# Identity matmuls into a spare bank around the first spread of a norm's factor, in four stages of a two-layer encoder

## The chip, the cores and the metric

One core of one Trainium2 chip runs the whole program in one launch. The metric is the device time of that launch in microseconds. The core has TensorE (PE in the rows, its weight loads PEld), VectorE (DVE), ScalarE (ACT), GpSimd (POOL) and SyncE (SP), which only issues transfers here. Each engine works through its own instructions in the order written and waits for the others through semaphores.

## The reference, cut to what matters

Two layers run over 1024 prompt frames and 8 streams of 16 frames, 1152 tokens together, with a model width of 1024. Every mixer and every feed-forward part is preceded and followed by an RMSNorm:

```
def rmsnorm(x, g):
    xf = x.astype(F32)
    xf = xf * lax.rsqrt(jnp.mean(xf * xf, axis=-1, keepdims=True) + EPS)
    return (xf * g.astype(F32)).astype(x.dtype)
...
    xp = xp + rmsnorm(mp, g[1])
    ...
    xp = xp + rmsnorm(swiglu(rmsnorm(xp, g[2]), *fw), g[3])
```

The change touches only work around this norm. Its extra products are used by nothing, so what is computed stays as it is.

## The kernel before, in words

Activations lie with the features on the partitions: a tensor is 8 tiles of 128 features by 1152 tokens, and the tokens are cut into three blocks of 384. A weight matrix is split into two f16 parts (w_hi, w_lo), and so is the input (x_hi, x_lo); `Core.multiply` makes one tile of 128 features from three f16 matmuls of 384 columns (L149 to L151). A unit of 8 tiles for one block is 24 of these.

Since the features lie on the partitions, the mean of a norm is a sum over partitions. `Rms` makes it in four steps, each on another engine. `sums`: three f32 matmuls against ones, one for each 128 tokens of the block (L210). `roots`: the square root on ScalarE (L216). `inverses`: the reciprocal on VectorE (L222). `spread`: three f32 matmuls of the inverse, broadcast, with the identity, which put the factor of every token on all partitions of a bank (L227).

`Lead` is the part of a stage that brings the input through the norm, and interleaves that with the first products of the stage. For block b, in `finish`: VectorE writes h, eight tiles (L434), ScalarE rounds each to x_hi (L476), and GpSimd forms x_lo of the first `pool_lo` tiles (L510), VectorE of the rest (L439). TensorE waits for each tile of x_lo in front of its three matmuls. `pool_lo` is 2 in the first stage, 4 in the second and third, 5 in the fourth. The squares for the norm of the next block are made by ScalarE (L465) and added up by GpSimd (L502): `in_turn` puts the first four tiles of block b+1 ahead of `finish(b)` and the other four behind it.

`Lead.tensor` is TensorE's order. In short: sums of block 0, spread of block 0, first unit of block 0, sums of block 1 (waits for L502), second unit of block 0 with the spread of block 1 in its middle, first unit of block 1, and so on. Where the previous stage left the norm of its output open, further sums and spreads stand ahead (`rms_y`); in the stages that are `early`, two of three blocks were done in the previous stage, so block 0's squares are there at once, and one `rms_y` block remains.

Four stages begin with such a lead and a norm of their input: the projection into queries, keys, values and gates (first stage, not early, no norm of an output), gate and up of layer 0 (second, early), the state-space mixer of layer 1 (third, early; its first units are TensorE matmuls of only 32 columns, L1423 to L1425), and gate and up of layer 1 (fourth, not early: three `rms_y` blocks ahead). Weights come through a ring of two buffers, filled by SyncE's queue long before these points.

Of the kernel before, what the change touches and what calls it, by code (L numbers as in the profile page):

```python
# [29 lines left out]
P = 128  # L30
# [3 lines left out]
BLOCKS, BW = 3, T // 3  # L34
BT = TT // BLOCKS
KD = D // P
# [21 lines left out]
class Core:  # L58


    def __init__(self, nc, ctx, segments):
        self.nc, self.ctx = nc, ctx
        self.stage_sems = []
        self.segments = segments
        self.starts = [0]
        for w, _ in segments:
            self.starts.append(self.starts[-1] + w.shape[0])
        most = max(f for _, f in segments)
        self.w_raw = self.sbuf("w_raw", [P, 2, most], F32)
        self.w_hi = self.sbuf("w_hi", [P, 2, most], F16)  # L70
        self.w_lo = self.sbuf("w_lo", [P, 2, most], F16)
        self.w_loaded = [self.sem("w_loaded0"), self.sem("w_loaded1")]
        self.w_hi_ready = self.sem("w_hi_ready")
        self.w_lo_ready = self.sem("w_lo_ready")
        self.x_stored = self.sem("x_stored")
        self.x_stores = 0
        self.kv_stored = self.sem("kv_stored")
        self.stage_sems = []
# [158 lines left out]
class Lead:  # L237
# [8 lines left out]

    def __init__(self, c, ctx, tag, post, pre, x_in, x_out, banks, bufs, pool_lo=5, early=False, tail=False):
        self.c, self.post, self.pre, self.x_in, self.x_out, self.pool_lo = c, post, pre, x_in, x_out, pool_lo  # L250
        self.early, self.tail = early, tail
        blocks = list(range(BLOCKS))
        self.res = [] if not post else RES_EARLY if tail else blocks[len(RES_EARLY):] if early else blocks
        self.squares = SQ_EARLY if tail else [] if not pre else blocks[len(SQ_EARLY):] if early else blocks
        self.pool_x = not pre
        self.xr, self.sq, self.h = bufs
        self.slots = self.xr.shape[1] if post else 0
        self.ring = self.sq.shape[1]

        self.x_loaded = [[c.sem(f"{tag}_x_loaded{b}{k}") for k in range(2)] for b in range(BLOCKS)]  # L260
        if post:
            self.rms_y = Rms(c, ctx, tag + "_post", banks, self.res)
            self.scaled, self.x_ready = c.sem(tag + "_scaled"), c.sem(tag + "_x_ready")
            self.x_pool = c.sem(tag + "_x_pool")
        if self.squares:
            self.sq_ready, self.sum_done = c.sem(tag + "_sq"), c.sem(tag + "_sum")
        if pre:
            self.rms_x = Rms(c, ctx, tag + "_pre", banks, blocks)
            self.h_ready, self.hi_ready, self.lo_pool, self.lo_dve = (
                c.sem(f"{tag}_{x}") for x in ("h", "hi", "lo_pool", "lo_dve"))  # L270
# [46 lines left out]

    def tensor(self, pe, work=None):  # L320
        if self.early and self.pre:
            self.rms_x.sums(pe, 0)
            self.rms_y.sums(pe, self.res[0])
            self.rms_x.spread(pe, 0)
            self.rms_y.spread(pe, self.res[0])
        elif self.post:
            for n in range(min(2, len(self.res))):
                self.rms_y.sums(pe, self.res[n])
            for n, b in enumerate(self.res):
                self.rms_y.spread(pe, b)  # L330
                if n + 2 < len(self.res):
                    self.rms_y.sums(pe, self.res[n + 2])
        if not self.pre:
            return
        if not self.early:
            self.sums(pe, 0)
            self.rms_x.spread(pe, 0)
        for b in range(BLOCKS):
            work(b, 0, self.tile_ready(pe, b))
            if b + 1 == BLOCKS:  # L340
                work(b, 1, None)
                return
            self.sums(pe, b + 1)
            spread_done = []

            def between(k):
                if k == KD // 2:
                    self.rms_x.spread(pe, b + 1)
                    spread_done.append(b)

            work(b, 1, between)
            if not spread_done:
                self.rms_x.spread(pe, b + 1)
# [169 lines left out]
def lead_buffers(c, ctx, tag, slots=2, ring=4, h=True):  # L523
    xr = c.sbuf(tag + "_xr", [P, slots, KD, BW], F32, ctx) if slots else None
    return xr, c.sbuf(tag + "_sq", [P, ring, BW], F32, ctx), c.sbuf(tag + "_h", [P, KD, BW], F32, ctx) if h else None
# [4 lines left out]
def stage_qkv(c, a, s):  # L530

    nc, n, rot = c.nc, 6, 5
    with ExitStack() as ctx:
# [3 lines left out]
        bank = [c.psum(f"qkv{b}", [P, 512], ctx) for b in range(3)]  # L537
        swapped = [c.psum(f"swapped{b}", [P, 512], ctx) for b in range(3)]
        lead = Lead(c, ctx, "n0_lead", None, (0, 0), a["x"], None, swapped,
                    lead_buffers(c, ctx, "n0", 0), pool_lo=2)  # L540
        tables_loaded = c.sem("tables_loaded")
        consts_loaded, eps_set = c.sem("consts_loaded"), c.sem("eps_set")
        acc_ready, raw_ready, swap_ready, v_ready = (c.sem(x) for x in
# [715 lines left out]
def stage_gate_up(c, tag, s, mid_hi, mid_lo, post, pre, x_in, x_out, early):  # L1259
# [3 lines left out]
    with ExitStack() as ctx:  # L1263
# [6 lines left out]
        sq = late_lo[:, 0:4 * BW].rearrange("p (k t) -> p k t", k=4)  # L1270
        h = late_lo[:, 4 * BW:(4 + KD) * BW].rearrange("p (j t) -> p j t", j=KD)
        lead = Lead(c, ctx, tag + "_lead", post, pre, x_in, x_out, bank[3:6], (xr, sq, h), 4 if early else 5,
                    early)
        acc_ready, sil_ready, mid_ready, hi_ready, lo_ready = (
            c.sem(f"{tag}_{x}") for x in ("acc", "sil", "mid", "hi", "lo"))
        block = ctx.enter_context(nc.Block())
# [83 lines left out]
def feed_forward(c, tag, s, layer, x_in, x_mid, x_out, early):  # L1360


    with ExitStack() as ctx:
        mid_hi = c.sbuf(tag + "_mid_hi", [P, FT, T], F16, ctx)
        mid_lo = c.sbuf(tag + "_mid_lo", [P, FT, T], F16, ctx)
        stage_gate_up(c, tag + "_gu", s, mid_hi, mid_lo, (layer, 1), (layer, 2), x_in, x_mid, early)
        c.end_stage()
        stage_project_y(c, tag + "_dn", s + 2 * FT, 2, DOWN_K, mid_hi, mid_lo, (layer, 3), x_mid, x_out)
        c.end_stage()
# [141 lines left out]
def stage_ssm(c, a, s, m, x_in, x_out):  # L1511
# [9 lines left out]
    with ExitStack() as ctx:  # L1521
# [22 lines left out]
        ps_x, ps_z, ps_bc = (c.psum("ss_" + x, [P, 512], ctx) for x in ("x", "zt", "bc"))  # L1544
# [5 lines left out]
        early = g_parts[:, :, :, :].rearrange("p a j t -> p (a j t)").bitcast(F32)  # L1550
# [1 line left out]
                    (xbc[:, 3:6, :].rearrange("p j t -> p (j t)")[:, 0:KD * BW].rearrange(  # L1552
                        "p (a j t) -> p a j t", a=1, j=KD),
                     early[:, 0:4 * BW].rearrange("p (k t) -> p k t", k=4),
                     early[:, 4 * BW:(4 + KD) * BW].rearrange("p (j t) -> p j t", j=KD)), 4, True)
        dt = Dt(c, s - 1, m, [ps_yo, ps_yd, ps_st, ps_x], *(
            x[:, :, :, :].rearrange("p a h t -> p (a h t)") for x in (seg_in, e)))

# [770 lines left out]
def build(nc, a):  # L2329
    c_ctx = ExitStack()  # L2330
    with c_ctx as ctx:
# [16 lines left out]
        with ExitStack() as mixer:  # L2348
            c.cat_hi, c.cat_lo = (c.sbuf(n, [P, KD, T], F16, mixer) for n in ("cat_hi", "cat_lo"))
            with ExitStack() as heads:  # L2350
                q = c.y[:, 0:4, :].rearrange("p j t -> p (j t)")
                c.q_prompt = q[:, 0:4 * SEQ].rearrange("p (n j q) -> p n j q", j=4, q=CHUNK)
                c.q_stream = q[:, 4 * SEQ:4 * T].rearrange("p (n j q) -> p n j q", j=4, q=STEP)
                c.k, c.v = c.y[:, 4, :], c.y[:, 5, :]
                stage_qkv(c, a, 0)
                c.end_stage()
                stage_mixer(c, a, 6)
                c.end_stage()
            stage_project_y(c, "ao", starts[1], 1, KD, c.cat_hi, c.cat_lo, (0, 1), a["x"], x1)
            c.end_stage()  # L2360
        feed_forward(c, "f0", starts[2], 0, a["x"], x1, x2, True)
        with ExitStack() as mixer:
            m = SSM(c, mixer)
            stage_ssm(c, a, starts[5], m, x1, x2)
            c.end_stage()
# [155 lines left out]
```

## Time and profile before

| | |
|---|---|
| median of 3 runs | 3245.62 us (3244.3 to 3248.39) |
| the profiled execution | 3244.88 us, span 3243.1 us |
| TensorE matmul, busy | 3002.9 us, 93% |
| VectorE, ScalarE, GpSimd, busy | 1319.9, 913.9, 704.5 us |
| mean granted TensorE clock | 0.959 |

The granted clock is the share of 2.4 GHz that the chip let TensorE run at; it has two levels here, 1.00 and 0.50 (1.2 GHz), and stretches that contain both show a mean. A row of the timeline gives start, length, engine, line, operation, output and inputs, how many equal instructions were merged, and in brackets how long the engine was idle before and what it waited for. The clock column reads 1.00 for everything before the first change that the profiler recorded, at about 36 us; in the first stage the length of equal instructions has to be read instead.

### The profile page before, as it was taken

How to read it: one execution, taken by the hardware profiler on the slowest of the kernel's cores; microseconds unless marked ns; L12 is line 12 of the kernel's file. 1: busy time of each engine (PE TensorE's matmuls, PEld its weight loads, DVE VectorE, ACT ScalarE, POOL GpSimd, SP SyncE). 2: the span in 40 equal slices, each digit the busy share in tenths (PEclk: the TensorE clock that was granted, in tenths of full speed). 3: DMA queues.
4: the chain of work that ended last, by engine and by line, in shares of the span. 5: the costliest groups of instructions: out<-in, count | busy, mean ns of one | idle time of the engine just before them, and what ended most of it. 6: DMA issues, size and time to landing. Idle time of an engine off the chain costs nothing. (4 is left out here: it accounts for less than half of the span.)

```text
span 3243.1 us, 46373 instructions
## 1 busy us (share of the span) xinstructions
PE 3002.9 (93%) x17722; PEld 1789.1 (55%) x17722; DVE 1319.9 (41%) x2062; ACT 913.9 (28%) x1736; POOL 704.5 (22%) x681
## 2 busy tenths in 40 slices
PE   6899896999999999689999899989879999999997
PEld 3565564666665666455555555555445666665664
DVE  4355336111111111579549648658673111111113
ACT  4233234222222111335325324424432222221111
POOL 3001005111111000527216316315332111110002
PEclk9999998999999999799999999999979999999998
DMA  3200223111111111310110110110131111111113
GB/s 112 56 20 27 27 69 113 45 45 45 45 45 55 36 44 54 116 59 24 65 59 24 66 59 24 55 63 30 53 131 49 45 42 45 42 45 54 45 57 105
DMA packets 78968, 178.30 MB, mean 55 GB/s; under 512 B 15216, under 2 KB 43504, under 8 KB 78704
## 3 DMA queue, kind: packets, MB, share of 16 engines
q1 hardware_dynamic: 78832, 176.50, 16.6%
q8 instruction: 84, 1.38, 0.2%
q14 instruction: 52, 0.43, 0.0%
HBM read 147.53 MB, written 28.94 MB: 54 GB/s over the span
## 5 line engine op out<-in xcount | busy, mean ns | idle before, releaser
L149 PE MATMUL f_gu<-x_hi,w_hi 128*128 128x384 f16 x2112 | 692.5, 328 | 10.3 <-POOL x_lo L510 9.5
L150 PE MATMUL f_gu<-x_lo,w_hi 128*128 128x384 f16 x2112 | 692.5, 328 | 0.0
L151 PE MATMUL f_gu<-x_hi,w_lo 128*128 128x384 f16 x2112 | 692.4, 328 | 0.0
L133 DVE SCALAR_TENSOR_TENSOR w_lo<-w_raw,w_hi 128x1024 f16<-128x1024 f32 (+1 forms) x151 | 199.4, 1321 | 744.6 <-ACT w_hi L122 744.6
L149 PE MATMUL f_dn<-f_mid_hi,w_hi 128*128 128x384 f16 x1056 | 346.0, 328 | 11.5 <-PEq L93 11.5
L150 PE MATMUL f_dn<-f_mid_lo,w_hi 128*128 128x384 f16 x1056 | 346.0, 328 | 0.0
L151 PE MATMUL f_dn<-f_mid_hi,w_lo 128*128 128x384 f16 x1056 | 345.8, 328 | 0.0
L1356 POOL TENSOR_TENSOR f_mid_lo<-f_gu_mid,f_mid_hi 128x384 f32 x132 | 120.4, 913 | 879.5 <-ACT f_mid_hi L1328 879.5
L149 PEld LDWEIGHTS f_gu<-x_hi,w_hi 128*128 128x128 f16 x2112 | 208.0, 98 | 156.5 <-POOL x_lo L510 11.9
L151 PEld LDWEIGHTS f_gu<-x_hi,w_lo 128*128 128x128 f16 x2112 | 207.7, 98 | 138.7 <-issue 3.4
L150 PEld LDWEIGHTS f_gu<-x_lo,w_hi 128*128 128x128 f16 x2112 | 207.5, 98 | 135.5 <-issue 2.0
L122 ACT ACTIVATE w_hi<-w_raw 128x1024 f16<-128x1024 f32 (+1 forms) x151 | 168.2, 1115 | 222.0 <-PE f_dn L151 209.9
L1344 DVE SCALAR_TENSOR_TENSOR f_gu_mid<-f_gu,f_gu_silu 128x384 f32<-128x384 f32 x132 | 73.4, 557 | 336.7 <-PE f_gu L151 336.7
L1328 ACT CAST f_mid_hi<-f_gu_mid 128x384 f32 (+1 forms) x132 | 67.4, 512 | 426.3 <-DVE f_gu_mid L1344 426.3
L1323 ACT ACTIVATE f_gu_silu<-f_gu 128x384 f32<-128x384 f32 x132 | 64.6, 491 | 355.4 <-PE f_gu L151 355.4
L149 PEld LDWEIGHTS f_dn<-f_mid_hi,w_hi 128*128 128x128 f16 x1056 | 104.1, 99 | 80.8 <-issue 13.8
L151 PEld LDWEIGHTS f_dn<-f_mid_hi,w_lo 128*128 128x128 f16 x1056 | 103.8, 98 | 69.2 <-issue 1.5
L150 PEld LDWEIGHTS f_dn<-f_mid_lo,w_hi 128*128 128x128 f16 x1056 | 103.7, 98 | 68.5 <-issue 1.4
L491 POOL TENSOR_TENSOR y<-y,f_dn_tail_xr 128x384 f32<-128x384 f32 x16 | 17.1, 1082 | 508.6 <-DVE y L394 508.6
L149 PE MATMUL ss_seg<-x_hi,w_hi 128*128 128x384 f16 x384 | 126.7, 330 | 0.0
L150 PE MATMUL ss_seg<-x_lo,w_hi 128*128 128x384 f16 x384 | 126.6, 330 | 0.0
L151 PE MATMUL ss_seg<-x_hi,w_lo 128*128 128x384 f16 x384 | 126.4, 329 | 0.0
(360 smaller groups left out, 5355.6 us busy)
## 6 DMA issues: line engine op xcount, KB each, us to landing
w_raw<-in_gate_up SPq DMA_DIRECT2D x88, 512.0 KB, 3.4
w_raw<-in_ssm_w SPq DMA_DIRECT2D x56, 512.0 KB, 3.6
w_raw<-in_down SPq DMA_DIRECT2D x32, 704.0 KB, 4.0
mid_x<-y SPq DMA_DIRECT2D x18, 768.0 KB, 4.3
w_raw<-in_ab_w_in SPq DMA_DIRECT2D x18, 512.0 KB, 3.6
ss_state<-in_state SPq DMA_DIRECT2D x32, 256.0 KB, 3.5
out_new_state<-ss_state SPq DMA_DIRECT2D x32, 256.0 KB, 2.3
f_dn_tail_xr<-mid_x SPq DMA_DIRECT2D x8, 768.0 KB, 5.3
```

Of the source, the lines that this page charges most:

```text
L122: self.nc.scalar.activation(self.w_hi[:, u % 2, 0:cols], self.w_raw[:, u % 2, 0:cols], AF.Copy, scale=WSCALE).then_inc(self.w_hi_ready, 1)
L133: self.nc.vector.scalar_tensor_tensor(self.w_lo[:, u % 2, 0:cols], self.w_raw[:, u % 2, 0:cols], WSCALE, self.w_hi[:, u % 2, 0:cols], ALU. ...
L149: self.nc.tensor.matmul(out, wh, xh, start=(first and k == 0), stop=False)
L150: self.nc.tensor.matmul(out, wh, xl, start=False, stop=False)
L151: mm = self.nc.tensor.matmul(out, wl, xh, start=False, stop=(last and k == k_tiles - 1))
L491: c.nc.gpsimd.tensor_tensor(y, y, self.xr[:, n % self.slots, j], ALU.add).then_inc(self.x_pool, 1)
L1323: nc.scalar.activation(sil[:, b, :], bank[b][:, 0:BW], AF.Silu, scale=1 / WSCALE).then_inc(sil_ready, 1)
L1328: nc.scalar.copy(mid_hi[:, ds(i, 1), blk(b)], mid[:, b, :].unsqueeze(1)).then_inc(hi_ready, 1)
L1344: nc.vector.scalar_tensor_tensor(mid[:, b, :], bank[3 + b][:, 0:BW], 1 / WSCALE, sil[:, b, :], ALU.mult, ALU.mult).then_inc(mid_ready, 1)
L1356: nc.gpsimd.tensor_tensor(mid_lo[:, ds(i, 1), blk(b)], mid[:, b, :].unsqueeze(1), mid_hi[:, ds(i, 1), blk(b)], ALU.subtract).then_inc(lo_r ...
```

## The change

`Lead` gets a spare bank and a function that multiplies the identity with itself into it. It is called 20 times between the sums and the spread of block 0, and 12 times between that spread and the first unit. Nothing reads the bank and no semaphore is touched. Three stages allocate a bank of their own for it, the third uses one that is idle at that time (ps_bc).

```
+    def keep_running(self, pe, n):
+
+        for _ in range(n):
+            pe.matmul(self.spare[:, 0:P], self.c.ident, self.c.ident, start=True, stop=True)
+
     def tensor(self, pe, work=None):
         if self.early and self.pre:
             self.rms_x.sums(pe, 0)
             self.rms_y.sums(pe, self.res[0])
+            self.keep_running(pe, 20)
             self.rms_x.spread(pe, 0)
             self.rms_y.spread(pe, self.res[0])
+            self.keep_running(pe, 12)
         elif self.post:
...
         if not self.early:
             self.sums(pe, 0)
+            self.keep_running(pe, 20)
             self.rms_x.spread(pe, 0)
+            self.keep_running(pe, 12)
         for b in range(BLOCKS):
             work(b, 0, self.tile_ready(pe, b))
...
         lead = Lead(c, ctx, "n0_lead", None, (0, 0), a["x"], None, swapped,
-                    lead_buffers(c, ctx, "n0", 0), pool_lo=2)
+                    lead_buffers(c, ctx, "n0", 0), pool_lo=2, spare=c.psum("n0_spare", [P, 512], ctx))
...
         lead = Lead(c, ctx, tag + "_lead", post, pre, x_in, x_out, bank[3:6], (xr, sq, h), 4 if early else 5,
-                    early)
+                    early, spare=c.psum(tag + "_spare", [P, 512], ctx))
...
-                     early[:, 4 * BW:(4 + KD) * BW].rearrange("p (j t) -> p j t", j=KD)), 4, True)
+                     early[:, 4 * BW:(4 + KD) * BW].rearrange("p (j t) -> p j t", j=KD)), 4, True, spare=ps_bc)
```

## Rows read from the trace of the kernel before

**Rows 1.** The page's busy times: us, share of the span, instructions.

```profile
PE 3002.9 (93%) x17722; PEld 1789.1 (55%) x17722; DVE 1319.9 (41%) x2062; ACT 913.9 (28%) x1736; POOL 704.5 (22%) x681
```

**Rows 2.** Timeline of the first stage's lead, block 0 into block 1.

```profile
16.71 1.41 PE L210 MATMUL swapped<-consts,acc 128*128 128x1 f32 x6 [16.71 <-POOL acc L502]
...
19.86 1.65 PE L227 MATMUL swapped<-consts,n_lead_pre_inv 128*128 128x128 f32 x6 [1.74 <-DVE n_lead_pre_inv L222]
...
21.55 4.29 DVE L434 SCALAR_TENSOR_TENSOR n_h<-y,gains,swapped 128x384 f32<-128x384 f32 x8 [1.74 <-PE swapped L227]
...
23.76 0.50 PE L149 MATMUL qkv<-x_hi,w_hi 128*128 128x384 f16 x1 [2.25 <-POOL x_lo L510]
...
32.98 0.83 PE L210 MATMUL swapped<-consts,acc 128*128 128x1 f32 x6 [2.00 <-POOL acc L502]
...
34.37 0.94 PE L227 MATMUL swapped<-consts,n_lead_pre_inv 128*128 128x128 f32 x6 [0.56 <-DVE n_lead_pre_inv L222]
```

**Rows 3.** Timeline of the second stage's lead, blocks 0 and 1.

```profile
501.98 2.69 PE L210 MATMUL f_gu<-consts,acc 128*128 128x1 f32 x12 [13.15 <-PEq L93]
...
504.53 1.63 PE L227 MATMUL f_gu<-consts,f_gu_lead_pre_inv 128*128 128x128 f32 x6
...
505.87 3.29 POOL L502 TENSOR_TENSOR acc<-acc,f_mid_lo 128x384 f32<-128x384 f32 x3 [6.92 <-ACT f_mid_lo L465]
...
509.12 4.16 POOL L510 TENSOR_TENSOR x_lo<-f_mid_lo,x_hi 128x384 f16<-128x384 f32 x4
...
510.40 4.55 DVE L439 TENSOR_TENSOR x_lo<-f_mid_lo,x_hi 128x384 f16<-128x384 f32 x4
...
518.66 0.83 PE L210 MATMUL f_gu<-consts,acc 128*128 128x1 f32 x6 [2.33 <-POOL acc L502]
...
521.29 0.83 PE L227 MATMUL f_gu<-consts,f_gu_lead_pre_inv 128*128 128x128 f32 x6
...
523.40 3.53 POOL L510 TENSOR_TENSOR x_lo<-f_mid_lo,x_hi 128x384 f16<-128x384 f32 x4 [0.33 <-ACT x_hi L476]
...
526.37 2.38 DVE L439 TENSOR_TENSOR x_lo<-f_mid_lo,x_hi 128x384 f16<-128x384 f32 x4
```

**Rows 4.** Timeline of TensorE alone in the fourth stage's lead.

```profile
2403.24 1.44 PE L210 MATMUL f_gu<-consts,acc 128*128 128x1 f32 x6 [6.04 <-POOL acc L502]
2405.24 1.65 PE L227 MATMUL f_gu<-consts,f_gu_lead_pre_inv 128*128 128x128 f32 x6 [0.56 <-DVE f_gu_lead_pre_inv L222]
2409.43 0.48 PE L149 MATMUL f_gu<-x_hi,w_hi 128*128 128x384 f16 x1 [2.53 <-POOL x_lo L510]
...
2421.45 1.44 PE L210 MATMUL f_gu<-consts,acc 128*128 128x1 f32 x6 [5.05 <-POOL acc L502]
```

**Rows 5.** Timeline of VectorE and GpSimd in the fourth stage, block 0.

```profile
2406.93 4.29 DVE L434 SCALAR_TENSOR_TENSOR f_mid_lo<-y,gains,f_gu 128x384 f32<-128x384 f32 x8 [0.15 <-PE f_gu L227]
...
2408.36 4.72 POOL L510 TENSOR_TENSOR x_lo<-f_mid_lo,x_hi 128x384 f16<-128x384 f32 x5
```

**Rows 6.** Timeline of the third stage: VectorE's h of block 1.

```profile
1347.01 3.24 DVE L434 SCALAR_TENSOR_TENSOR ss_g_parts<-y,gains,ss_seg 128x384 f32<-128x384 f32 x6 [3.51 <-PE ss_seg L227]
```

**Rows 7.** Stretches of TensorE: length, PE busy (instructions), granted clock, DMA share, GB/s.

```profile
504.50:507.20 2.70, 2.70 (x13) 0.50 1.00 372
507.40:510.60 3.20, 0.46 (x4) 1.00 0.71 256
510.80:514.00 3.20, 2.98 (x10) 0.50 0.00 0
...
2385.00:2415.30 30.30, 17.35 (x67) 0.50 0.76 252
2418.90:2425.50 6.60, 4.05 (x15) 0.50 0.33 119
```

**Rows 8.** L227 in another stage at full clock: ns of one, min, median, max.

```profile
L227 PE MATMUL f_dn_tail<-consts,f_dn_tail_post_inv x24: 272/275/275, 1293.9 to 3213.2; 128*128 128x128 f32 x24
```

More of the change, by code:

```diff
@@ L237, with __init__ @@
 class Lead:
-    def __init__(self, c, ctx, tag, post, pre, x_in, x_out, banks, bufs, pool_lo=5, early=False, tail=False):
+    def __init__(self, c, ctx, tag, post, pre, x_in, x_out, banks, bufs, pool_lo=5, early=False, tail=False,
+                 spare=None):
+        self.spare = spare
         self.c, self.post, self.pre, self.x_in, self.x_out, self.pool_lo = c, post, pre, x_in, x_out, pool_lo
@@ L315, in sync_end, with keep_running @@
             sp.wait_ge(self.c.x_stored, 16 * self.c.x_stores)
+    def keep_running(self, pe, n):
+        for _ in range(n):
+            pe.matmul(self.spare[:, 0:P], self.c.ident, self.c.ident, start=True, stop=True)
     def tensor(self, pe, work=None):
@@ L323, in tensor @@
             self.rms_y.sums(pe, self.res[0])
+            self.keep_running(pe, 20)
             self.rms_x.spread(pe, 0)
             self.rms_y.spread(pe, self.res[0])
+            self.keep_running(pe, 12)
         elif self.post:
@@ L336, in tensor @@
             self.sums(pe, 0)
+            self.keep_running(pe, 20)
             self.rms_x.spread(pe, 0)
+            self.keep_running(pe, 12)
         for b in range(BLOCKS):
@@ L539, in stage_qkv @@
         lead = Lead(c, ctx, "n0_lead", None, (0, 0), a["x"], None, swapped,
-                    lead_buffers(c, ctx, "n0", 0), pool_lo=2)
+                    lead_buffers(c, ctx, "n0", 0), pool_lo=2, spare=c.psum("n0_spare", [P, 512], ctx))
         tables_loaded = c.sem("tables_loaded")
@@ L1272, in stage_gate_up @@
         lead = Lead(c, ctx, tag + "_lead", post, pre, x_in, x_out, bank[3:6], (xr, sq, h), 4 if early else 5,
-                    early)
+                    early, spare=c.psum(tag + "_spare", [P, 512], ctx))
         acc_ready, sil_ready, mid_ready, hi_ready, lo_ready = (
@@ L1554, in stage_ssm @@
                      early[:, 0:4 * BW].rearrange("p (k t) -> p k t", k=4),
-                     early[:, 4 * BW:(4 + KD) * BW].rearrange("p (j t) -> p j t", j=KD)), 4, True)
+                     early[:, 4 * BW:(4 + KD) * BW].rearrange("p (j t) -> p j t", j=KD)), 4, True, spare=ps_bc)
         dt = Dt(c, s - 1, m, [ps_yo, ps_yd, ps_st, ps_x], *(
```

## The prediction

> **What bounds the kernel now.** I read the page's busy times first: TensorE is busy for 93% of the span [rows 1], so whatever holds TensorE up outside its rare gaps costs its full length. Only the first block of four stages is touched, so the rest was read there. The timeline of the first stage's lead [rows 2] shows a serial hand-over: TensorE forms the sums (L210), ScalarE the root, VectorE the inverse, TensorE spreads the inverse into the bank (L227), VectorE makes h (L434), ScalarE rounds it, GpSimd and VectorE form x_lo, and only then does L149 start. Behind the block GpSimd adds the squares of the next one, and TensorE's next L210 waits for that addition: 2.00 us at 32.98 [rows 2], 2.33 us at 518.66 [rows 3], 5.05 us at 2421.45 [rows 4]. The reader is to see in this that the lead is a latency chain through five engines in which the matmuls of block 0 have slack and the spread has none. Last I read the granted clock of short stretches [rows 7].
>
> **The filler in front of the spread.** One f32 matmul of 128x128 is two PE records (three tiles make x6), so 20 calls are 40 instructions and 12 calls are 24. At 1.2 GHz 13 such instructions took 2.70 us, 0.208 each [rows 7]; with the first and last edges in, I use 0.214. At 2.4 GHz six took 0.83 us [rows 3], of which the last alone is 0.27 [rows 8], so 0.111 each. The 40 therefore take 8.5 us at the low level and 4.4 us at the high one. The leads begin at the low one: six L210 take 1.41 or 1.44 us there [rows 2, 4] against 0.83 at the high one [rows 2, 3]. In which part of the filler does the clock rise? Dense spreads from 504.53 on were answered by a rise at about 507.3, 2.8 us later [rows 3, 7]; the 384-column matmuls from 2409.43 on by one at about 2415.3, 5.9 us later [rows 4, 7]. I take the middle, 4.4 us: 4.4/0.214 = 20.6 instructions at the low level, 19.4 at 0.111 = 2.2 us, together T = 6.6 us. The bounds are 5.8 (rise after 2.8 us) and 7.3 (after 5.9); outside them stand 4.4 (high from the start) and 8.5 (never).
>
> What covers it? The wait between sums and spread: 1.74 us in the first stage [rows 2], 0.56 us in the fourth [rows 4], and nothing in the second, where the sums of the second norm fill it and L227 follows at 504.53 inside the 2.69 us of L210's twelve [rows 3]. The third stage repeats the second's pattern. So most of the filler stands in front of an instruction on the chain, behind which h waits.
>
> In program order the spread cannot start before the last filler. The Trainium skill says so too (TensorE: Matmul & The Clock Gate, "Step-by-step: what each phase is for"): the engine pulls weight loads ahead, but matmuls stay in program order. By this rule the cost is the whole T less the old gap; were a ready matmul let past, the cost would be at most one filler, some 0.2 us a stage. No row here has a ready matmul behind unneeded ones, so the trace can't confirm it.
>
> Stage by stage, from the moment the filler can start (the pace of the last sum):
> - First: the sixth L210 starts 5 x 0.214 behind 16.71 and the filler 0.2 behind that [rows 2]: 17.98 to 24.6, so L227, at 19.86 before, is 4.7 us late. It then runs at the high level, 0.83 instead of 1.65 us: 0.8 back. h is 3.9 us late, and so is all behind it, since GpSimd was waiting. **+3.9**
> - Second: L227 is T = 6.6 us late, 0.8 back: h +5.8. But GpSimd was late before for another reason: it added three squares from 505.87 to 509.16 and began x_lo at 509.12, 2.96 us after L227's end at 506.16, where block 1 needs 1.28 us (523.40 against L227's end at 522.12) [rows 3]. These additions now run under the filler: 1.7 us back. x_lo's four then take 3.53 instead of 4.16, as in block 1: 0.6 back. VectorE's four L439 fall from 4.55 to 2.38 in the same way, so its chain is +3.6 and no later. **+3.5**
> - Third: same order, same stage pattern. **+3.5**
> - Fourth: filler from 2404.55 to 2411.15, L227 5.9 late, 0.8 back; x_lo began 1.43 us after h (2408.36 against 2406.93) [rows 5], 0.2 back. **+4.9**
>
> Sum: 15.8 us.
>
> **The filler behind the spread.** 24 instructions at 0.111 take 2.7 us; the first x_lo came 2.2 us after L227's end (21.51 to 23.76) [rows 2]. So TensorE starts its block 0.5 us late, in the second and third stages some 1 to 2 us late, since their second norm's L227 stands between. Ten 384-column instructions took 2.98 us at the low level [rows 7], so at twice the clock three (one tile) take about 0.45 us, while tiles come every 0.54 us or more (h's eight in 4.29 us) [rows 2]: TensorE has caught up by the fourth tile. Cost 0; the cover is the wait of 2.00 to 5.05 us in front of the next L210, and without it it would be those 0.5 to 2 us in each stage. For the same reason the faster matmuls of block 0 (24 instructions, up to 3.6 us) give nothing back: they end sooner and wait longer.
>
> **What the clock does next.** TensorE now ends block 0 earlier against the chain. In the first stage the wait before the next L210 grows from 2.00 to nearly 4 us. From 507.40 to 510.60 TensorE was busy for 0.46 us, and at 510.80 the clock was down [rows 7], 3.4 us after the dense work stopped. So L210 at 32.98 falls to the low level in about half of the cases and the L227 at 34.37 behind it in more: 0.6 us (1.41 or 1.44 against 0.83) and 0.7 us (1.65 against 0.94) [rows 2, 4]; I enter +0.9. In the second stage the wait grows from 2.33 to about 2.8 us; if it falls there, sums, four tiles and the spread cost 3 us, entered at a fifth: +0.6. In the third, block 1's sums, tiles and L227 run at the low level now, with VectorE idle for 3.51 us until L227 ends [rows 6], and a clock that held from the filler would give 3 us back; TensorE's many 32-column matmuls leave it nearly idle between, so I enter 0 and keep -3 for the range.
>
> Total 15.8 + 1.5 = 17.3 us. The profiled execution took 3244.88 us with a span of 3243.1, and 0.74 us less than the median of the runs. On its own time the sum gives 3262.2 us.
>
> **Rivals.**
> - The filler never raises the clock: two equal f32 operands into one bank may not be answered as spreads were. Against it, the rise at 507.3 followed only spreads of just this shape [rows 7]. Then T is 8.5 and L227 keeps 1.65: 1.9 + 0.8 more in each, 10.8 in all, less the entries for falls: 15.8 + 10.8 = 26.6, 3271.5 us.
> - The filler is cheaper: the clock is up almost from its start, or the third stage's 3 us come back. T = 4.4 in all four gives 15.8 - 8.8 = 7.0; with half of it and the 3 us, 8.4. About 3253 us.
> - Nothing changes, because the filler is spent inside waits only: 3245 us. For it speaks the 1.74 us gap; against it, 0.56 and 0 us in three of four stages against at least 4.4 us.
> - Faster: the clock, once up, stays up over the whole lead. Behind block 0 six stretches on the path run at 1.2 GHz (block 2 in the first two stages, blocks 1 and 2 in the last two), each like the one from 2418.90 to 2425.50 of which 4.05 us were busy [rows 7] or up to 5.9 us long as above; at 5.5 us each, double speed gives 2.8: 16.8 in all, against 15.8: 3243.9, and with an early rise (T = 5.8, 3 us less) 3241. It decides only if all six are won. Against it: the clock fell 3.4 us after a stop, and these blocks stand behind waits of up to 5.05 us [rows 4], which the change doesn't fill. By the Trainium skill (same page, "What's actually happening") the throttled state is the default and activity releases it; by that rule alone filling the wait is right, and block 0 would gain as above. The trace agrees on the release at 507.3, and its waits for GpSimd say that block 0's gain isn't on the path.
>
> **How the numbers follow.** What a measurement of this kernel can tell is about 0.2%, 6.5 us. Forecast 0.75, no rise 0.10, cheaper 0.08, nothing 0.04, faster 0.03. Faster by over 0.2% would need 3239.1: 0.02; within: 0.05 (nothing, and part of faster); slower 0.93. The range reaches from just above the cheap case, where all four stages rise early and the third gains (3255), to the case of no rise (3272); it leaves out the cheap, the unchanged and the faster cases and little of the forecast.
>
> **What would show it.** 40 PE records of the filler ahead of L227 in each stage, 6 to 7 us long, with their spacing halving inside; L227 of block 0 late by 4.7, 6.6, 6.6 and 5.9 us and lasting 0.83; the second stage's x_lo beginning 1.2 us after h; TensorE waiting longer than before for GpSimd's sums before block 1. Wrong would be: L227 starting as soon as its inverse is there, TensorE not waiting in front of block 1's L210, or a granted clock that stays at 1.00 over the waits behind block 0.

## The result, and the profile after

The kernel with the identity products takes 3268.61 us in the median of four runs (3267.34 to 3269.98), the kernel before 3244.96 us on the same chip (3244.17 to 3248.39). The ratio is 1.0071, with a 95% interval of 1.0053 to 1.0088: slower, by 23.7 us where 17.3 were forecast. The profiled execution took 3269.98 us with a mean granted clock of 0.958 (0.959 before). Three of the experiments below had one execution far slower than their others (7834.39, 3285.02 and 4790.90 us), which the ratios leave out.

In the kernel after, the filler is L325, h is L445 (L434 before), the squares are added by GpSimd in L513 (L502), and x_lo is formed in L521 (GpSimd, L510) and L450 (VectorE, L439). L210, L222 and L227 keep their numbers.

First the page's span and busy times of the kernel after, which answer to [rows 1]:

```profile
span 3268.2 us, 46885 instructions
...
PE 3035.9 (93%) x17978; PEld 1824.8 (56%) x17978; DVE 1316.4 (40%) x2062; ACT 913.5 (28%) x1736; POOL 702.6 (21%) x681
```

256 TensorE instructions more, 33.0 us more of TensorE, and a span 25.1 us longer; the other engines do what they did. The share of TensorE stays at 93% and tells nothing; where the time went stands in the timelines. The first stage's lead after, against [rows 2]:

```profile
16.41 1.41 PE L210 MATMUL swapped<-consts,acc 128*128 128x1 f32 x6 [16.41 <-POOL acc L513]
17.69 7.66 PE L325 MATMUL n_spare<-consts 128*128 128x128 f32 x40
...
19.44 0.18 DVE L222 RECIPROCAL n_lead_pre_inv<-n_lead_pre_root 128x3 f32<-128x3 f32 x1 [1.59 <-ACT n_lead_pre_root L216]
...
25.18 0.83 PE L227 MATMUL swapped<-consts,n_lead_pre_inv 128*128 128x128 f32 x6
25.85 2.84 PE L325 MATMUL n_spare<-consts 128*128 128x128 f32 x24
26.06 4.29 DVE L445 SCALAR_TENSOR_TENSOR n_h<-y,gains,swapped 128x384 f32<-128x384 f32 x8 [6.44 <-PE swapped L227]
...
37.47 1.41 PE L210 MATMUL swapped<-consts,acc 128*128 128x1 f32 x6 [3.50 <-POOL acc L513]
...
39.45 1.65 PE L227 MATMUL swapped<-consts,n_lead_pre_inv 128*128 128x128 f32 x6 [0.57 <-DVE n_lead_pre_inv L222]
```

The inverse is there at 19.62 (19.44 + 0.18), and its spread starts at 25.18, directly behind the 40th instruction of the filler. VectorE stands idle for 6.44 us where it waited 1.74, and GpSimd, and through it the next L210, come later by as much. The spread itself lasts 0.83 instead of 1.65 us: the clock has risen. The sums and the spread of block 1 are at the low level (1.41 and 1.65 us), where they had 0.83 and 0.94 in [rows 2].

The second stage's lead after, against [rows 3]:

```profile
506.49 2.69 PE L210 MATMUL f_gu<-consts,acc 128*128 128x1 f32 x12 [13.16 <-PEq L93]
509.04 6.11 PE L325 MATMUL f_gu_spare<-consts 128*128 128x128 f32 x40
514.99 0.83 PE L227 MATMUL f_gu<-consts,f_gu_lead_pre_inv 128*128 128x128 f32 x6
...
515.86 4.29 DVE L445 SCALAR_TENSOR_TENSOR f_mid_lo<-y,gains,f_gu 128x384 f32<-128x384 f32 x8 [6.17 <-PE f_gu L227]
516.33 2.84 PE L325 MATMUL f_gu_spare<-consts 128*128 128x128 f32 x24
517.10 3.54 POOL L521 TENSOR_TENSOR x_lo<-f_mid_lo,x_hi 128x384 f16<-128x384 f32 x4 [3.43 <-ACT x_hi L487]
...
520.07 4.00 DVE L450 TENSOR_TENSOR x_lo<-f_mid_lo,x_hi 128x384 f16<-128x384 f32 x4
...
521.20 5.24 POOL L513 TENSOR_TENSOR acc<-acc,f_mid_lo 128x384 f32<-128x384 f32 x4 [0.56 <-ACT f_mid_lo L476]
...
522.86 0.34 PE L149 MATMUL f_gu<-x_hi,w_hi 128*128 128x384 f16 x1 [0.52 <-DVE x_lo L450]
...
524.12 0.34 PE L149 MATMUL f_gu<-x_hi,w_hi 128*128 128x384 f16 x1 [0.60 <-DVE x_lo L450]
...
526.49 1.44 PE L210 MATMUL f_gu<-consts,acc 128*128 128x1 f32 x6 [1.71 <-POOL acc L513]
...
531.59 1.26 PE L227 MATMUL f_gu<-consts,f_gu_lead_pre_inv 128*128 128x128 f32 x6
```

And stretches of it, with length, TensorE busy (instructions), the other engines, then granted clock, DMA share and GB/s:

```profile
509.10:512.20 3.10, 3.10 (x17) 3.10 (x16) 0.18 (x1) 1.91 (x5) 1.67 (x2) 0.53 1.02 366
512.40:514.90 2.50, 2.50 (x25) 2.50 (x24) 0.00 (x0) 0.00 (x0) 1.12 (x2) 1.00 0.75 269
519.00:522.60 3.60, 3.27 (x20) 1.57 (x17) 3.60 (x6) 3.32 (x8) 2.90 (x4) 1.00 0.00 0
522.80:526.40 3.60, 1.32 (x6) 0.42 (x6) 3.60 (x6) 0.52 (x1) 3.31 (x3) 0.89 0.00 0
526.50:532.30 5.80, 5.80 (x22) 3.94 (x23) 2.49 (x5) 1.78 (x4) 2.98 (x3) 0.50 0.25 89
```

Inside the filler the pace nearly doubles: 17 instructions in the first 3.10 us, 25 in the next 2.50. Then the clock is lost again: from 522.80 on TensorE has little to do, since the last two tiles wait for VectorE's x_lo, and block 1's sums, tiles and spread (526.50 to 532.30) run at 0.50. In [rows 3] the same block began with an L210 of 0.83 us and reached its L227 2.63 us later; now it takes 5.10 us.

TensorE in the third and the fourth stage after, the fourth against [rows 4]:

```profile
1337.55 6.55 PE L325 MATMUL ss_bc<-consts 128*128 128x128 f32 x40
1343.94 0.83 PE L227 MATMUL ss_zt<-consts,dt_lead_pre_inv 128*128 128x128 f32 x6
...
2421.77 1.44 PE L210 MATMUL f_gu<-consts,acc 128*128 128x1 f32 x6 [6.04 <-POOL acc L513]
2423.08 6.51 PE L325 MATMUL f_gu_spare<-consts 128*128 128x128 f32 x40
2429.43 0.83 PE L227 MATMUL f_gu<-consts,f_gu_lead_pre_inv 128*128 128x128 f32 x6
...
2444.62 1.44 PE L210 MATMUL f_gu<-consts,acc 128*128 128x1 f32 x6 [6.19 <-POOL acc L513]
```

To sum it up I use two measures. The **path part** of a stage is how much longer it takes from block 0's L210 to block 1's L210: 21.06 against 16.27 us in the first stage (+4.8), 20.00 against 16.68 in the second (+3.3), 20.44 against 16.66 in the third (+3.8), 22.85 against 18.21 in the fourth (+4.6). The **lateness** compares the same matmul in both traces and notes how much later it starts, over a whole lead and over what lies between two leads:

| kernel | lead 1 | lead 2 | lead 3 | lead 4 | the leads | outside them |
|---|---|---|---|---|---|---|
| after | 5.60 | 6.57 | 3.77 | 6.04 | +22.0 | +3.2 |

The leads hold 22.0 of the 25.1 us. 16.5 of them are the path part, the other 5.5 the clock behind the filler: 0.8, 3.2, 0 and 1.4 us in the four stages.

### The profile page after: what moved, and what is told of

Its sections match the earlier page's. It is cut to its first block and busy times, and to the rows that moved or that the text cites. A ratio compares the mean times of both kernels' runs of the same rounds, so it can differ in the third digit from the quotient of the medians.

```text
span 3268.2 us, 46885 instructions
## 1 busy us (share of the span) xinstructions
PE 3035.9 (93%) x17978; PEld 1824.8 (56%) x17978; DVE 1316.4 (40%) x2062; ACT 913.5 (28%) x1736; POOL 702.6 (21%) x681
## 5 line engine op out<-in xcount | busy, mean ns | idle before, releaser
L502 POOL TENSOR_TENSOR y<-y,f_dn_tail_xr 128x384 f32<-128x384 f32 x16 | 17.1, 1080 | 509.1 <-DVE y L405 509.1
```

Of the source, the lines that this page charges most:

```text
L502: c.nc.gpsimd.tensor_tensor(y, y, self.xr[:, n % self.slots, j], ALU.add).then_inc(self.x_pool, 1)
```

## The experiments

All are edits of the kernel after. The theories in the expectations are three: that what stands in front of the spread costs its length less the old gap, what stands behind it nothing, and that a clock lost or held in blocks 1 and 2 is an account of its own.

**One half at a time.** The first kernel drops the 12 calls behind the spread, the second the 20 ahead of it.

```
e1:          self.rms_x.spread(pe, 0)
-            self.keep_running(pe, 12)
e2:
-            self.keep_running(pe, 20)
             self.rms_x.spread(pe, 0)
```

> Only the 20 products between sums and spread stay; the 12 behind the spread are gone. Theory P (on the path stands what is in front of the spread, less the old gap; the 12 behind it lie in TensorE's wait for GpSimd): 3266 to 3271 us, within 2 us of the changed kernel's 3268.6. Rival R (the 12 behind delay block 0's unit and so the whole stage): 24 instructions at 0.111 us are 2.7 us, less the old wait, some 0.5 to 2 us a stage, so 3263 or less.

> Only the 12 products behind the spread stay. Theory P: 3244 to 3248 us, the kernel before within what can be told: they now run mostly at the low clock (24 instructions at 0.214, 5.1 us, against a gap of 2.2 us), block 0's unit starts up to 3 us late, and its wait for GpSimd's sums shrinks by as much. Rival R: those 3 us in each of four stages pass on, 3257 us. Rival G (the raised clock is worth something in block 0): 3239 us or less.

The first measured 3262.81 us, 1.0055 of the kernel before (1.0039 to 1.0072), with leads 21.3 us late; the second 3247.68 us, 1.0008 (0.9998 to 1.0018), with leads 2.8 us late. The second lies in its range. The first does not: it is over 3 us under the 3266 that I had as the lower end, and just inside the "3263 or less" of the rival by which the 12 behind delay the stage. That median alone can't tell the two apart, for the intervals of this kernel and of the kernel after overlap (1.0039 to 1.0072 and 1.0053 to 1.0088). The traces speak against the rival: without the 12 the leads are only 0.7 us less late, and in the second kernel the 12 alone add 3.1 us. So nearly the whole cost is the half ahead of the spread. In the second kernel block 1's L210 comes 18.22 us after block 0's in the fourth stage, where it was 18.21 before. That kernel's small lateness is not on the chain through h: 2.0 of its 2.8 us arise in lead 4 behind that L210, where the clock rose later in block 1 (L227 of 1.49 instead of 0.83 us).

**The length of the filler ahead of the spread.** 10 and 40 calls instead of 20, with the 12 behind left.

```
-            self.keep_running(pe, 20)
+            self.keep_running(pe, 10)
```

> 10 instead of 20 products in front of the spread, 12 behind. Theory P: 20 instructions nearly all at the low clock, T = 4.3 us instead of 6.6 to 7.6; h late by 2.4, 2.0, 2.0 and 3.4 us in the four stages, 9.8 in all, plus 1 to 4 us of low clock elsewhere: 3255 to 3259 us. A cost that is paid for the change as such (a longer program, the bank, the clock's later course) would leave it above 3263.

> 40 instead of 20 products in front of the spread. Theory P: 40 more instructions, all at the high clock that the first 20 products have brought, 40 x 0.111 = 4.4 us more in each of four stages, none of it covered: 3268.6 + 17.8 = 3286 us (3284 to 3289). If the clock were not held by these products: 0.214 each, 8.6 us a stage, 3303 us. If the cost were for the change as such: below 3275 us.

With 10 calls 3255.25 us, 1.0036 (1.0022 to 1.0050), at the lower end of what was expected; with 40 calls 3281.98 us, 1.0128 (1.0111 to 1.0145). The timeline of TensorE in the second stage of the kernel with 40:

```profile
505.35 2.69 PE L210 MATMUL f_gu<-consts,acc 128*128 128x1 f32 x12 [13.42 <-PEq L93]
507.90 11.77 PE L325 MATMUL f_gu_spare<-consts 128*128 128x128 f32 x80
519.50 0.83 PE L227 MATMUL f_gu<-consts,f_gu_lead_pre_inv 128*128 128x128 f32 x6
...
531.00 1.44 PE L210 MATMUL f_gu<-consts,acc 128*128 128x1 f32 x6 [1.71 <-POOL acc L513]
```

Set beside the same instructions of the others, with T from the start of the filler to the start of the spread:

| second stage | T | first L210 to block 1's L210 |
|---|---|---|
| before | 0 | 16.68 |
| 10 calls | 4.41 | 19.13 |
| 20 calls, none behind | 5.90 | 19.95 |
| 20 calls (after) | 5.95 | 20.00 |
| 40 calls | 11.60 | 25.65 |

From 20 to 40 calls T grows by 5.65 us and so does the path. In the first stage it is the same: T is 7.49 us with 20 calls and 10.93 with 40, 3.44 more, and the path is 24.49 against 21.06 us, 3.43 more. The leads are late by 11.8, 22.0 and 39.7 us with 10, 20 and 40 calls. The kernel with 40 came out some 2 us under the 3284 us that I had as its lower end, although its leads, 17.7 us later than with 20, are as expected; its trace is 6.3 us early outside the leads (see the last table).

**Everything behind the spread.** The 20 calls ahead go, and 32 stand where 12 stood: the same instructions, in another place.

```
-            self.keep_running(pe, 20)
             self.rms_x.spread(pe, 0)
-            self.keep_running(pe, 12)
+            self.keep_running(pe, 32)
```

> The same 32 products in each stage as in the changed kernel, but all of them behind the spread. Theory P (place decides, not number): 64 instructions take 9 to 10 us there and start block 0's unit some 7 us late, but that has slack; about 1.5 us pass on in the first stage, 2 in the second, 2 to 3 in the third, 0 in the fourth: 3246 to 3255 us. If the number of products decided, 3266 to 3270 as in the changed kernel.

3244.97 us, 0.9999 (0.9990 to 1.0009): the time of the kernel before, just under my range. TensorE in its fourth stage:

```profile
2407.43 1.65 PE L227 MATMUL f_gu<-consts,f_gu_lead_pre_inv 128*128 128x128 f32 x6 [0.56 <-DVE f_gu_lead_pre_inv L222]
2408.88 9.46 PE L325 MATMUL f_gu_spare<-consts 128*128 128x128 f32 x64
...
2423.68 0.83 PE L210 MATMUL f_gu<-consts,acc 128*128 128x1 f32 x6 [1.44 <-POOL acc L511]
```

From L227 to block 1's L210 it is 16.25 us, against 16.21 in [rows 4], with 64 instructions and 9.46 us of TensorE more in between. The wait for the first x_lo (2.53 us in [rows 4]) is gone and the wait for GpSimd has shrunk from 5.05 to 1.44 us, which pays for 6.1 of the 9.46 us; block 0's products, now at the high level, for the rest. The third stage's path is as long as before too (16.70 against 16.66 us), but in the first and second the same way is 17.13 against 16.27 and 17.91 against 16.68 us: there block 1's L210 follows the last product without a wait, and 0.9 and 1.2 us are passed on. That the whole took no longer is a balance: the clock gave back about 3 us, most of it in block 1 of the third and fourth stages. I had expected up to 10 us of cost here, because I took TensorE's slack for smaller than it is (by 0.6 to 3 us in each of the first three stages) and entered nothing for the clock.

**The filler in the waits for GpSimd.** Here no product stands near the spread of block 0. They stand in front of the sums that wait for GpSimd: those of blocks 1 and 2, and those of block 0 in the first and fourth stages. There are about as many as the wait there is long.

```
+        self.fill = {'n0_lead': (4, 8, 8), 'f0_gu_lead': (0, 10, 24), 'dt_lead': (0, 4, 12),
+                     'f1_gu_lead': (14, 18, 22)}.get(tag, (0, 0, 0))
...
         if not self.early:
+            self.keep_running(pe, self.fill[0])
             self.sums(pe, 0)
-            self.keep_running(pe, 20)
             self.rms_x.spread(pe, 0)
-            self.keep_running(pe, 12)
...
+            self.keep_running(pe, self.fill[b + 1])
             self.sums(pe, b + 1)
```

(and the two calls of the early branch go too). The second kernel of the kind fills only waits that had been longest: `{'f0_gu_lead': (0, 0, 24), 'dt_lead': (0, 0, 12), 'f1_gu_lead': (0, 18, 22)}`.

> No product in front of a spread or behind it. Instead they stand in front of the sums, where TensorE waits for GpSimd anyway, and fewer than fill the wait: 4, 8, 8 ahead of the sums of blocks 0, 1, 2 in the first stage; 0, 10, 24 in the second; 0, 4, 12 in the third; 14, 18, 22 in the fourth. Theory P: their length is covered, and in the stretches behind them that began at 1.2 GHz (block 2 of the second stage, blocks 1 and 2 of the fourth, maybe block 2 of the third) the clock is up, some 2.5 us each: 3234 to 3240 us. Rival C (the low clock in these units is hidden, as in block 0): 3243 to 3248. Rival W (the products outlast the waits because the low clock doubles them): above 3249.

> As the one before, but only in the long waits: 24 ahead of block 2's sums in the second stage, 12 in the third, 18 and 22 in the fourth; none elsewhere. Theory P: 3235 to 3241 us. Rival C: 3243 to 3248.

3235.45 us, 0.9970 (0.9959 to 0.9981), and 3237.09 us, 0.9974 (0.9965 to 0.9984): both in their ranges, faster than the kernel before and than the one after, with leads 8.8 and 7.6 us early. TensorE in the first of them, second stage and fourth stage:

```profile
517.51 2.39 PE L326 MATMUL f_gu_spare<-consts 128*128 128x128 f32 x20
...
537.23 0.83 PE L210 MATMUL f_gu<-consts,acc 128*128 128x1 f32 x6 [0.93 <-POOL acc L512]
...
2413.41 4.18 PE L326 MATMUL f_gu_spare<-consts 128*128 128x128 f32 x36
2417.43 0.73 PE L210 MATMUL f_gu<-consts,acc 128*128 128x1 f32 x6
...
2434.79 0.83 PE L210 MATMUL f_gu<-consts,acc 128*128 128x1 f32 x6 [0.91 <-POOL acc L512]
```

In the fourth stage block 1's sums take 0.73 us where [rows 4] had 1.44. They follow the filler without a wait, and come 18.72 us after block 0's (18.21 before): here the 18 calls outlast the wait, by half a microsecond. Stretches from the end of block 0's products to the end of the lead, leads 2 and 4, in the kernel before:

```profile
516.20:552.00 35.80, 25.35 (x138) 14.64 (x138) 23.66 (x41) 16.43 (x31) 16.90 (x17) 0.90 0.13 45
2416.40:2457.00 40.60, 26.83 (x134) 15.04 (x135) 26.81 (x45) 18.00 (x34) 21.43 (x21) 0.83 0.16 59
```

and in the kernel with filled waits:

```profile
517.50:553.00 35.50, 32.59 (x221) 22.17 (x220) 25.51 (x44) 17.72 (x34) 17.79 (x18) 1.00 0.15 49
2413.30:2448.00 34.70, 30.86 (x213) 21.46 (x212) 23.61 (x41) 16.96 (x32) 19.33 (x19) 1.00 0.19 69
```

The clock holds at 1.00 over both, from 0.90 and 0.83. So a raised clock in blocks 1 and 2 is worth something, and what holds it costs nothing if it lies in a wait.

**More of it.** The first stage's lead was the only one that lost (+1.3 us) with filled waits. This kernel has 12 instead of 8 calls in its middle wait, and 9 calls more behind each later spread. These stand in the branch of the units that don't take the spread into their middle, and only the first stage goes through it: the 44 additional instructions in the trace all lie in its spare bank.

```
+        self.fill = {'n0_lead': (4, 12, 8), ...
...
             if not spread_done:
                 self.rms_x.spread(pe, b + 1)
+                self.keep_running(pe, 9)
```

> As the version with covered products, with 12 instead of 8 ahead of block 1's sums in the first stage, and 9 behind each spread of blocks 1 and 2 of the first stage, where TensorE waits 2.2 us for the first x_lo. If the first stage's block 2 still loses by the low clock: 1 to 2.5 us less than the covered version, 3233 to 3235. If its tiles are paced by x_lo alone: the same, 3235 to 3237.

3236.17 us, 0.9977 (0.9969 to 0.9986): no better than without, as the second of the two expectations had it. Its reason is not borne out, for lead 1 did gain: it went from +1.3 to -1.1 us. The second and third stayed where they were (-2.6, -4.0), the fourth, which the edit doesn't touch, went from -3.4 to -2.5, and 3.5 us came in outside the leads. Which of the two edits turned lead 1 isn't told apart.

**Both.** The kernel after as it is, and filled waits ahead of the later sums besides. If the path cost and the clock are two accounts, they must add.

```
+        self.fill = {'n0_lead': (0, 12, 8), 'f0_gu_lead': (0, 7, 24), 'dt_lead': (0, 0, 12),
+                     'f1_gu_lead': (0, 18, 22)}.get(tag, (0, 0, 0))
```

> The changed kernel (20 in front, 12 behind the first spread) with covered products added ahead of the later sums: 12 and 8 in the first stage, 7 and 24 in the second, none and 12 in the third, 18 and 22 in the fourth. Theory P (two separate effects that add up): the filler in front of the spread costs its 16 us still, the clock no longer falls in front of block 1 of the second stage and later: 3250 to 3257 us. If the raised clock made the filler in front pay: 3240 or less. If the added products only prolong the leads: 3265 or more.

3252.00 us, 1.0028 (1.0015 to 1.0041), inside what was expected. The path part here is 4.5, 4.7, 4.1 and 4.6 us in the four stages (T came out at 7.24, 7.29, 6.70 and 6.30), 17.9 together. With the 8.8 us that the filled waits gave back alone this makes 9.1, and the leads are 10.7 us late: the accounts add, to 1.6 us in the total. Stage by stage they do so less well: the four leads are 4.5, 4.7, 1.0 and 0.6 us late, where the two accounts give 5.8, 2.1, 0.1 and 1.2. The largest gap is in the second stage. TensorE and GpSimd there:

```profile
522.66 1.73 PE L326 MATMUL f_gu_spare<-consts 128*128 128x128 f32 x14
524.55 0.83 PE L210 MATMUL f_gu<-consts,acc 128*128 128x1 f32 x6 [0.16 <-POOL acc L516]
...
527.18 0.83 PE L227 MATMUL f_gu<-consts,f_gu_lead_pre_inv 128*128 128x128 f32 x6
...
536.37 4.91 POOL L516 TENSOR_TENSOR acc<-acc,f_mid_lo 128x384 f32<-128x384 f32 x4 [1.38 <-ACT f_mid_lo L479]
...
539.17 5.52 PE L326 MATMUL f_gu_spare<-consts 128*128 128x128 f32 x48
544.53 0.73 PE L210 MATMUL f_gu<-consts,acc 128*128 128x1 f32 x6
```

GpSimd's last addition ends at 541.28, but the 24 calls ahead of block 2's sums run on until 544.53: block 1's products ended later here than in the kernel with filled waits (14.62 us after the L210 of their block, 10.78 there), so that the same filler outlasts what is left of the wait, by some 3 us. With seven products in the wait of 1.71 us, the L210 of block 1 is at 0.83 again and its L227 follows 2.63 us later, as in [rows 3], where the kernel after needs 5.10.

**All kernels together.** The medians, against that of the kernel before on the same chip, and the lateness of one trace each:

| kernel | median, us more than before | the leads | outside them |
|---|---|---|---|
| after: 20 ahead, 12 behind | +23.7 | +22.0 | +3.2 |
| 20 ahead | +18.2 | +21.3 | +0.7 |
| 12 behind | +3.1 | +2.8 | +2.1 |
| 10 ahead, 12 behind | +10.7 | +11.8 | -3.1 |
| 40 ahead, 12 behind | +37.4 | +39.7 | -6.3 |
| 32 behind | -0.7 | -0.9 | +0.2 |
| waits filled | -10.2 | -8.8 | +0.4 |
| the long waits filled | -8.6 | -7.6 | +3.4 |
| waits filled, and more | -6.8 | -10.3 | +3.5 |
| after, waits filled | +9.0 | +10.7 | -2.6 |

The leads alone give each median within 3.5 us. What lies outside them goes both ways and averages 0.2 us over the ten.

## Why the prediction was right in its sign and 6 us short

The profiled execution is 7.8 us over the forecast (3269.98 against 3262.2): 0.7 from the path parts (16.5 against 15.8), 4.0 from the clock behind the filler (5.5 against 1.5) and 3.2 from outside the leads.

**The filler in front of the spread: right.** The spread waits for the last filler. From the start of the filler to the spread it is 7.49, 5.95, 6.39 and 6.35 us, mean 6.55, where T = 6.6 was entered with bounds of 5.8 and 7.3; only the first stage lies outside them, by 0.2. L227 lasts 0.83 us in all four. The lower bound was badly founded: I counted the 2.8 us to the rise from the first spread at 504.53, though TensorE had been at work without a break since the sums at 501.98 [rows 3]. That T lies above it nevertheless is partly luck. The path parts are 4.8, 3.3, 3.8 and 4.6 us against 3.9, 3.5, 3.5 and 4.9: 16.5 against 15.8. The first stage makes the difference, for the clock rose later there. The second stage behaved as worked out: GpSimd's additions run under the filler, and its x_lo begins 1.24 us after h (517.10 against 515.86) and takes 3.54 us. VectorE's part of x_lo did not fall to the forecast 2.38 us but to 4.00 from 4.55 [rows 3], for GpSimd was adding squares beside it from 521.20 on. It has no part in the sum of the path, since the next L210 waits for GpSimd, but TensorE's last two tiles waited for it, and that matters below.

**Program order: now seen.** That a matmul which is ready isn't let past earlier ones that nobody needs could not be read from the trace before. The Trainium skill says that matmuls stay in order (TensorE: Matmul & The Clock Gate, "Step-by-step: what each phase is for"), and this trace agrees: an inverse ready at 19.62, its spread at 25.18, both rows above. The series of 10, 20 and 40 calls says the same without a rule.

**The filler behind the spread: right, and with more room than thought.** The leads are 22.0 us late with it and 21.3 without, which is less than the 1.5 us by which T differed in the first stage between the two; and 32 calls there cost nothing in the total, with 2 us passed on in the first two stages and 3 us won back by the clock. The forecast 2.7 us for 24 instructions are 2.84.

**What the clock does next: the step that was mis-sized.** +1.5 us was entered, 5.5 measured. In the first stage I had +0.9 and the trace shows 0.8. In the second I gave the loss of about 3 us a chance of a fifth and so entered 0.6; it came in full (3.2), in the kernels with 10, 20 and 40 calls alike. My reason was the length of the wait: 2.33 us before, survived at the high level [rows 3], and perhaps 2.8 after. The wait became shorter, 1.71 us, and the clock fell all the same. What had changed was the work ahead of it: with block 0 at 2.4 GHz TensorE ran out of tiles and worked for 1.32 of the last 3.60 us, the wait included; of the 1.98 us before the wait it stood still in a third, for the 0.60 us in which the last tile waited for VectorE's x_lo, and the tile before it had waited 0.52 us just ahead of that. I had looked at the wait in front of the instruction alone, and not at how empty the microseconds before it had become. In the kernel before, the low level itself had stretched these products until 516.33, nearly without holes (3.91 us busy of the 4.00 in the first row), and then came the wait; the second row is the wait with the last products ahead of it, at 1.00:

```profile
512.00:516.00 4.00, 3.91 (x18) 1.79 (x18) 4.00 (x6) 0.70 (x2) 3.71 (x5) 0.73 0.00 0
514.20:518.60 4.40, 2.13 (x13) 1.07 (x11) 4.40 (x7) 1.04 (x2) 3.97 (x4) 1.00 0.00 0
```

The last kernel supports this: seven products in just that wait bring the 0.83 us back. That the holes did it, and not where in time they fell, is argued and not shown, though it came out alike in four kernels. The first stage speaks against holes alone: the kernels with 10, 20 and 40 calls bring the same block 0 (TensorE busy for 3.10 of the 7.40 us ahead of the L210) to the same wait (3.51, 3.50 and 3.51 us), and that L210 lasts 0.83, 1.41 and 0.83 us. There the moment at which the wait came seems to have decided, which no run here varies by itself, and the agreement of 0.8 with 0.9 us is in part luck. In the fourth stage, where I entered nothing, 1.4 us were lost: block 1's L227 began 4.64 us after its sums in the kernel before, in the first row below, and begins 5.10 after them now, in the second, because the clock rose later inside the block; 0.5 us more came behind that L227, and 0.5 in block 2.

```profile
2426.09 0.83 PE L227 MATMUL f_gu<-consts,f_gu_lead_pre_inv 128*128 128x128 f32 x6
```

```profile
2449.72 1.33 PE L227 MATMUL f_gu<-consts,f_gu_lead_pre_inv 128*128 128x128 f32 x6
```

The third gave nothing, as entered.

**Outside the leads: no step of mine.** The trace is 3.2 us late there in steps where a low stretch begins or ends elsewhere, +3.5 between the third lead and the fourth. Ten kernels have -6.3 to +3.5 us there, with a mean near nothing. Not all of it is shown to be scatter: right behind the third lead, up to 1391 us of the kernel before, five kernels lose 1.4 to 1.6 us (this one, 20 ahead alone, 10, 40, and 32 behind), and the other five 0.4 at most. With one trace of each, it stays open whether the change has a part in that. The medians of the kernel after and its neighbours carry this scatter; 23.7 us is best read as the 22 us of the leads and about 2 us from outside them.

**The rivals.** *Never raises the clock* is refuted by the doubling inside the filler and by L227 at 0.83 us. *Cheaper* is refuted by T, 5.95 us at least, and by the third stage, which gave nothing back. *Nothing changes* fails for the filler as placed, and is what moving it behind the spread gives (0.9999). *Faster* was wrong for this kernel, as the clock was down again in block 1 of all four leads, but the worth that it rested on is there: held through the waits, the clock gave back 8.8 us over the leads, about half of the 16.8 I had worked out for six stretches. (The list wasn't whole: in the first stage block 1's products ran at the low level as well, 0.50 from 36.50 to 43.00.) The range of 3255 to 3272 us holds the result.

## What to carry to other kernels

An instruction that is there only to keep TensorE's clock up costs its full length, less the old gap, where a matmul on the chain stands behind it, and nothing where the next instruction waits for another engine anyway, as long as it ends before that wait does: look for the second kind of place, and count how long the wait is, again after every other change to the stage. Raising the clock ahead of work that then waits for other engines was lost here, for the faster work only made the following gap emptier; what paid was to fill the gaps in front of the later blocks. Where a few microseconds of clock decide, compare the same instruction in both traces, stage by stage, and let what lies outside the edited stages be the measure of the scatter.

## What of the hardware I had not expected

- The length of a wait didn't tell whether the clock was lost. It was lost over 1.71 us and survived 2.33 us in the same place, and 2.71 us there with the 12 calls behind alone; in the first stage it survived 3.51 us in two kernels and was down after 3.50 in another. The 1.71 us stood where the work ahead of it was sparse (1.32 us busy of 3.60 up to the next L210, the wait included, where the kernel before had 2.13 of 4.40; in the kernel before the same products came without holes).
- Equal fillers last differently, because the rise comes at another point of them: T was 5.95 to 7.49 us in four places of one execution, and in the first stage 5.97 (20 ahead, none behind) and 7.49 us (after) in two.
- The same kernel scatters, in part with the clock it is granted. The kernel before ran from 3238.7 to 3250.4 us over all its runs here, with 3242.15 us at a mean clock of 0.960 and 3250.37 at 0.957 as examples (but 3244.43 at 0.956 too): twice the 5.5 us of the change's own clock account.
- VectorE's x_lo took longer when GpSimd worked beside it, whatever GpSimd did: its four took 2.38 us where GpSimd was idle for most of them, 4.55 us beside GpSimd's x_lo and then its squares (both times in [rows 3]), and 4.00 us beside squares alone from 521.20 on.
